# Delta rule of a hybrid decoder block: placing solved blocks on ScalarE, a later fourth product step, exchanged PSUM banks

## The chip, the cores and the metric

One Trainium2 chip, 8 NeuronCores. Every core runs the same program, and the time of a run is that of the slowest core, in microseconds (us) of device time. Engines are named as in the profile: PE is TensorE, DVE is VectorE, ACT is ScalarE, POOL is GpSimd, SP is SyncE (it issues the transfers here). Each engine works through its own instructions in the order written; they meet only at semaphores.

## The reference

The block has two branches over 2048 tokens. The change lies in branch A, the gated delta rule with 4 heads of 128. Cut to what matters here:

```python
L = jnp.where(strict, jnp.einsum('bhnid,bhnjd->bhnij', k_beta, k) * decay, 0.0)
t_inv = lax.linalg.triangular_solve(eye + L, jnp.broadcast_to(eye, L.shape),
                                    left_side=True, lower=True, unit_diagonal=True)
u = jnp.einsum('bhnij,bhnje->bhnie', t_inv, v_beta)
w = jnp.einsum('bhnij,bhnjd->bhnid', t_inv, k_beta * jnp.exp(g)[..., None])
def step(S, inp):
    w_c, u_c, qd_c, a_c, kd_c, gl_c = inp
    v_new = u_c - jnp.einsum('bhcd,bhde->bhce', w_c, S)
    ...
    S = S * jnp.exp(gl_c)[..., None, None] + jnp.einsum('bhcd,bhce->bhde', kd_c, v_new)
```

So for each head and chunk a unit lower triangular matrix is inverted, and then a state S is carried through the chunks one after the other.

## The kernel before, in words

The kernel has phases one after the other: projections and convolutions, the delta rule (`phase_delta`, the one changed), attention, output. Every core does the whole delta rule, in float32, with chunks of 128 tokens: 16 chunks, in 4 passes of 4 chunks (`Q` = 4), 4 heads (`STREAMS`) each. A pass has 16 matrices of 128x128. Two passes are a group (`PER` = 2), so group 0 holds passes 0 and 1 and group 1 holds passes 2 and 3, 32 matrices each. The order of all work is written out by hand, engine by engine.

**Preparation.** For pass n, TensorE makes decays and key products in four PSUM banks (`psB` for even n, `psA` for odd), ScalarE takes the exponentials, and VectorE's `products(n)` multiplies the two into `LT` (four 128x512 instructions, L1135). ScalarE's `gather(n)` then copies the 32x32 diagonal blocks out of `LT` into `dl_rows` (four copies); it waits for all four products of its pass.

**Solve.** VectorE transposes the gathered blocks of a group (`blocks_in`), and solves all 128 blocks of 32x32 at once by 30 steps of substitution, two instructions each (L1152, L1154). `blocks_out` transposes the solved blocks into the compact tiles `Xc` (L1160) and `Yc` (L1161), and six copies place them in the large zeroed tiles: two into `X` (L1167), four into `Y[g]` (L1169).

**Level steps.** From 32 to 64 to 128 by block inversion, per pass n: TensorE `level5_first` (needs `Xc`), ScalarE copies the result to `T5` (`dl_T` in the profile); TensorE `level5` (needs `T5`, `Yc`), ScalarE copies it to `X` and `Y` (three copies, semaphore `s_y5c`); TensorE `level6_first` (needs these and the blocks in `X`), ScalarE copies it to `T6` (`dl_Lg`); TensorE `level6`, ScalarE copies it to `Y` (`s_y6c`). TensorE does each step for both passes of the group before the next step, and so did ScalarE:

```python
def levels(g):
    for step in (level5_first, level5, level6_first, level6):
        for n in range(g * PER, (g + 1) * PER):
            step(n)
```

Results of the first halves land in `psA`, of the second halves in `psB` (`level_banks`).

**Scan.** `state(t)` for the 16 chunks: per head, TensorE KS (L1318, into `psA[i]`), VectorE `residual` (L1177), TensorE V (L1324, needs Y), ScalarE `vn`, TensorE (L1337), VectorE S (L1182). Chunks 0 to 7 use group 0; in their course VectorE solves group 1 (nine of its 30 substitutions ahead of chunk 0, the others three at a time between `residual` and S). Then come group 1's level steps, then chunks 8 to 15. Transfers for the queries and for attention are issued by SP when TensorE's `level6` has been done (`s_y6`).

The order on ScalarE is: prepare 0 and 1, gather 0 and 1, prepare 2 and 3, gather 2, gather 3, level steps of group 0, scan.

Of the kernel before, what the change touches and what calls it, by code (L numbers as in the profile page):

```python
# [873 lines left out]
def phase_delta(nc, k, ins, a_s, qa_s, z_s, q_s, k_s, v_s):  # L874
# [27 lines left out]
    with ExitStack() as ctx:  # L902
# [53 lines left out]

        def level_banks(n):

            return (psA, psB), 2 * (n % PER)

        @block.sync
        def _(sp):
# [70 lines left out]
        @block.scalar  # L1033
        def _(act):
            def copy(dst, src, scale=1.0):
                return nc.scalar.activation(dst, src, ACT.Copy, scale=scale)

            def prepare(n):
                for i in STREAMS:
                    act.wait_ge(s_dt, upto(n, i))  # L1040
                    nc.scalar.activation(flat(LT[group(n)][:, span(n, i), :]), ps(n)[i][:, :], ACT.Exp).then_inc(s_d, 1)
                for i in STREAMS:
                    act.wait_ge(s_tk, upto(n, i))
                    copy(KT_[:, n, i].rearrange("p q t -> p (q t)"), ps(n)[i][:, :]).then_inc(s_kt, 1)

            def gather(n):
                act.wait_ge(s_lt, upto(n))
                if n >= PER:
                    act.wait_ge(s_in, group(n))
                for b in range(P // BLK):  # L1050
                    copy(rows_in[quad(b), span(n), :], LT[group(n)][quad(b), span(n), quad(b)]).then_inc(s_rows, 1)

            def level5_first(n):
                (a, _), j = level_banks(n)
                act.wait_ge(s_t5, n + 1)
                copy(T5[quad(1), n % PER, :], a[j][quad(1), :])
                copy(T5[quad(3), n % PER, :], a[j + 1][quad(3), :]).then_inc(s_t5c, 1)

            def level5(n):
                (_, b), j = level_banks(n)  # L1060
                g = group(n)
                act.wait_ge(s_y5, n + 1)
                copy(X[quad(1), span(n), 0:BLK], tiles32(b[j][quad(1), :]), -1.0)
                copy(Y[g][quad(2), span(n), quad(3)], tiles32(b[j + 1][quad(2), :]), -1.0)
                copy(Y[g][quad(0), span(n), quad(1)], tiles32(b[j][quad(0), :]), -1.0).then_inc(s_y5c, 1)

            def level6_first(n):
                (a, _), j = level_banks(n)
                act.wait_ge(s_t6, n + 1)
                for h in range(2):  # L1070
                    last = copy(T6[highest, n % PER, h * NB:(h + 1) * NB], a[j + h][highest, :])
                last.then_inc(s_t6c, 1)

            def level6(n):
                (_, b), j = level_banks(n)
                g, k0 = group(n), n % PER * PK
                act.wait_ge(s_y6, n + 1)
                for h in range(2):
                    last = copy(Y[g][lowest, k0 + h * PK // 2:k0 + (h + 1) * PK // 2, highest], tiles64(b[j + h][lowest, :]), -1.0)
                last.then_inc(s_y6c, 1)  # L1080

            def levels(g):
                for step in (level5_first, level5, level6_first, level6):
                    for n in range(g * PER, (g + 1) * PER):
                        step(n)

            def state(t):
                for i in STREAMS:
                    act.wait_ge(s_pv, t * HEADS + i + 1)
                    copy(vn[:, i], bankV(i), 1.0 if own(t) else k.erest[:, i, t:t + 1]).then_inc(s_vn, 1)  # L1090
                if own(t):
                    for i in STREAMS:
                        act.wait_ge(s_o, (t - TT + OT) * HEADS + i + 1)
                        copy(oS[:, i, t - TT + OT], bankO(i)).then_inc(s_oc, 1)
                if t == LAST * Q:
                    for i in STREAMS:
                        act.wait_ge(s_tq, i + 1)
                        copy(QT[:, i].rearrange("p j c t -> p (j c t)"), psB[i][:, :]).then_inc(s_qt, 1)

            prepare(0)  # L1100
            prepare(1)
            gather(0)
            gather(1)
            prepare(2)
            prepare(3)
            gather(2)
            gather(3)
            levels(0)
            for t in range(EARLY):
                state(t)  # L1110
            levels(1)
            for t in range(EARLY, TT):
                state(t)
            for i in STREAMS:
                act.wait_ge(s_oc, OT * HEADS)
                nc.scalar.activation(sq[:, i], oS[:, i], ACT.Square).then_inc(s_sq, 1)
            for i in STREAMS:
                act.wait_ge(s_oz, i + 1)
                copy(hi[:, i], flat(oz[:, i])).then_inc(s_hi, 1)

        @block.vector
        def _(dve):
# [6 lines left out]
            def products(n):  # L1129
                for i in STREAMS:  # L1130
                    dve.wait_ge(s_g, upto(n, i))
                    if n == LAST:
                        dve.wait_ge(s_di, i + 1)
                    lt = flat(LT[group(n)][:, span(n, i), :])
                    nc.vector.tensor_tensor(lt, ps(n)[i][:, :], lt, ALU.mult).then_inc(s_lt, 1)  # L1135
# [20 lines left out]
            def blocks_out(g):  # L1156
                dve.wait_ge(s_fwd, 2 * (g + 1) * STEPS)
                if g:
                    dve.wait_ge(s_y5, PER)
                nc.vector.transpose(Xc[:, :, :].rearrange("p k j -> p j k"), T[:, :, :].rearrange("p i j -> p j i")).then_inc(s_out, 1)  # L1160
                nc.vector.transpose(Yc[:, :, :].rearrange("p k i -> p i k"), T[:, :, :]).then_inc(s_out, 1)  # L1161
                dve.wait_ge(s_out, 2 * (g + 1))
                dve.wait_ge(s_zero, 2 + g)
                if g:
                    dve.wait_ge(s_t6, PER)
                for b in range(2):
                    nc.vector.tensor_copy(X[quad(b), :, quad(b)], Xc[quad(b), :, :]).then_inc(s_place, 1)  # L1167
                for b in (2, 3, 0, 1):
                    nc.vector.tensor_copy(Y[g][quad(b), :, quad(b)], Yc[quad(b), :, :]).then_inc(s_place, 1)  # L1169

            def residual(t):
                n, q = t // Q, t % Q
# [14 lines left out]
            for j in range(1, STEPS + 1):  # L1187
                substitute(0, j)
                if j == 10:
                    products(2)  # L1190
                if j == 20:
                    products(3)
            blocks_out(0)
            dve.wait_ge(s_neg, 1)
            dve.wait_ge(s_state, 1)
            blocks_in(1)
# [34 lines left out]
        def _(pe):  # L1231
# [25 lines left out]
            def level5_first(n):  # L1257
                (a, _), j = level_banks(n)
                g, k0 = group(n), n % PER * PK
                if n % PER == 0:  # L1260
                    pe.wait_ge(s_out, 2 * g + 1)
                for m in range(PK):
                    c = slice(m * BLK, (m + 1) * BLK)
                    nc.tensor.matmul(a[j][quad(1), c], LT[g][quad(0), k0 + m, quad(1)], Xc[quad(0), k0 + m, :], start=True, stop=True)
                    last = nc.tensor.matmul(a[j + 1][quad(3), c], LT[g][quad(2), k0 + m, quad(3)], Xc[quad(2), k0 + m, :], start=True, stop=True)
                last.then_inc(s_t5, 1)

            def level5(n):
                (_, b), j = level_banks(n)
                g, k0 = group(n), n % PER * PK  # L1270
                pe.wait_ge(s_t5c, n + 1)
                if n % PER == 0:
                    pe.wait_ge(s_out, 2 * g + 2)
                for m in range(PK):
                    c = slice(m * BLK, (m + 1) * BLK)
                    t, y = T5[quad(1), n % PER, c], Yc[quad(1), k0 + m, :]
                    nc.tensor.matmul(b[j][quad(1), c], y, t, start=True, stop=True)
                    nc.tensor.matmul(b[j + 1][quad(2), c], T5[quad(3), n % PER, c], Yc[quad(3), k0 + m, :], start=True, stop=True)
                    last = nc.tensor.matmul(b[j][quad(0), c], t, y, start=True, stop=True)
                last.then_inc(s_y5, 1)  # L1280
# [29 lines left out]
            def state(t):  # L1310
                n, q = t // Q, t % Q
                g = group(n)
                for i in STREAMS:
                    if t == 0:
                        pe.wait_ge(s_state, 1)
                    else:
                        pe.wait_ge(s_S, t * HEADS - HEADS + i + 1)
                    nc.tensor.matmul(bankKS(i), KT_[:, n, i, q, :], S[:, i], start=True, stop=True).then_inc(s_ks, 1)  # L1318
# [745 lines left out]
```

## Time and profile before

| | |
|---|---|
| median of 3 runs | 883.27 us (882.33 to 883.83) |
| profiled execution | 884.2 us |
| its span on the slowest core (core 2) | 882.5 us |
| spans of the 8 cores | 877.6 to 882.5 us |
| busy share of the span: PE, DVE, ACT, POOL | 89%, 58%, 40%, 18% |
| mean granted TensorE clock of the cores | 0.930 to 0.940 |

The span runs from the first to the last instruction of one core; the execution's own time is 1.7 us longer. Shares are means over phases with different limits. The delta phase takes from 529 to 713 us of the span, and the two stretches that the change touches are around 580 to 615 us (group 0) and 648 to 675 us (group 1).

### The profile page before, as it was taken

What the parts mean: (1) busy time and instruction counts of PE and PEld (TensorE: products, weight loads), DVE (VectorE), ACT (ScalarE), POOL (GpSimd) and SP (SyncE); (2) the same over time, 40 slices, a digit from 0 to 9 for tenths busy, and PEclk for the clock granted to TensorE, in tenths of its full rate; (3) what the DMA queues carried; (4) which work ended last, traced back from release to release, by engine and by line L of the source; (5) the groups of instructions that cost most, each with busy time, mean ns of one, the idle gap of its engine ahead of it and who ended that gap; (6) DMA issues with size and microseconds to landing.
All of it is one profiled execution on the core that took longest, in us unless ns stands there. A gap on an engine that the chain in (4) does not pass through costs nothing. (4 is left out here: it accounts for less than half of the span.)

```text
span 882.5 us, 14178 instructions; the slowest of 8 cores (877.6 to 882.5 us)
## 1 busy us (share of the span) xinstructions
PE 786.4 (89%) x5546; PEld 697.6 (79%) x5546; DVE 510.4 (58%) x1026; ACT 355.3 (40%) x781; POOL 160.9 (18%) x163
## 2 busy tenths in 40 slices
PE   4999999999869999999999998929779959998597
PEld 3899988888658887888888887929779936777596
DVE  4554543333526777655555543796962658887681
ACT  5555532212323343333333334724233447774440
POOL 1000002822201121110000007400100033444330
PEclk9899999999979999999999999965976969999699
DMA  7543423333261344545355348301114979630351
GB/s 218 187 122 108 97 61 120 84 84 95 73 143 48 76 110 110 129 106 145 91 143 137 91 125 219 74 1 43 55 50 86 220 153 285 135 103 7 118 168 49
DMA packets 132706, 98.64 MB, mean 112 GB/s; under 512 B 14240, under 2 KB 120736, under 8 KB 132512
## 3 DMA queue, kind: packets, MB, share of 16 engines
q1 hardware_dynamic: 132640, 97.74, 42.2%
q8 instruction: 44, 0.72, 0.4%
q14 instruction: 22, 0.18, 0.1%
HBM read 70.98 MB, written 26.74 MB: 111 GB/s over the span
## 5 line engine op out<-in xcount | busy, mean ns | idle before, releaser
L58 PE MATMUL ap_ps<-ap_w_hi,h_hi 128*128 128x260 f32 (+1 forms) x400 | 133.6, 334 | 6.0 <-DVE ap_w_lo L425 4.5
L60 PE MATMUL ap_ps<-ap_w_hi,h_lo 128*128 128x260 f32 (+1 forms) x400 | 130.7, 327 | 0.0
L59 PE MATMUL ap_ps<-ap_w_lo,h_hi 128*128 128x260 f32 (+1 forms) x400 | 130.1, 325 | 0.0
L764 DVE SCALAR_TENSOR_TENSOR cp_acc<-cp_ps,taps,cp_acc 128x512 f32<-128x512 f32 (+2 forms) x96 | 72.0, 750 | 71.1 <-ACT cp_acc L700 68.9
L58 PE MATMUL cp_ps<-h_hi,cp_kv_hi 128*128 128x512 f32 x256 | 101.8, 397 | 6.1 <-DVE cp_kv_lo L753 6.1
L59 PE MATMUL cp_ps<-h_lo,cp_kv_hi 128*128 128x512 f32 x256 | 100.6, 393 | 0.0
L60 PE MATMUL cp_ps<-h_hi,cp_kv_lo 128*128 128x512 f32 x256 | 100.4, 392 | 0.0
L58 PEld LDWEIGHTS ap_ps<-ap_w_hi,h_hi 128*128 128x128 f32 x400 | 76.6, 191 | 12.8 <-DVE ap_w_lo L425 5.1
L60 PEld LDWEIGHTS ap_ps<-ap_w_hi,h_lo 128*128 128x128 f32 x400 | 76.4, 191 | 6.4
L59 PEld LDWEIGHTS ap_ps<-ap_w_lo,h_hi 128*128 128x128 f32 x400 | 76.7, 192 | 5.9
L58 PE MATMUL cp_ps_own<-h_hi,cp_own_hi 128*128 128x256 f32 (+1 forms) x224 | 65.5, 292 | 3.4 <-DVE cp_own_lo L753 3.4
L59 PE MATMUL cp_ps_own<-h_lo,cp_own_hi 128*128 128x256 f32 (+1 forms) x224 | 63.2, 282 | 0.0
L60 PE MATMUL cp_ps_own<-h_hi,cp_own_lo 128*128 128x256 f32 (+1 forms) x224 | 63.2, 282 | 0.0
L58 PEld LDWEIGHTS cp_ps<-h_hi,cp_kv_hi 128*128 128x128 f32 x256 | 48.6, 190 | 15.8 <-DVE cp_kv_lo L753 6.5
L700 ACT ACTIVATE cp_acc<-cp_ps,taps 128x512 f32<-128x512 f32 x32 | 22.0, 687 | 90.5 <-PE cp_ps L60 90.5
L60 PEld LDWEIGHTS cp_ps<-h_hi,cp_kv_lo 128*128 128x128 f32 x256 | 48.5, 189 | 10.5
L59 PEld LDWEIGHTS cp_ps<-h_lo,cp_kv_hi 128*128 128x128 f32 x256 | 48.6, 190 | 9.2
L708 ACT ACTIVATE cp_silu<-cp_acc 128x512 f32<-128x512 f32 (+1 forms) x36 | 21.9, 608 | 84.2 <-DVE cp_acc L764 84.2
L1628 ACT ACTIVATE at_E<-at_psS,at_negm 128x512 f32<-128x512 f32 (+1 forms) x64 | 42.5, 671 | 12.8 <-DVE at_negm L1682 12.5
L344 POOL TENSOR_TENSOR ap_rs<-ap_ss,minus_half 128x8 f32<-128x8 f32 x18 | 29.5, 1637 | 97.0 <-DVE ap_ss L481 97.0
L58 PEld LDWEIGHTS cp_ps_own<-h_hi,cp_own_hi 128*128 128x128 f32 x224 | 42.6, 190 | 4.3 <-DVE cp_own_lo L753 4.3
L449 DVE SCALAR_TENSOR_TENSOR h_lo<-ap_psT,norm_w_sb,h_hi 128x128 fp32r<-128x128 f32 x128 | 34.6, 344 | 18.2 <-ACT h_hi L380 18.2
(261 smaller groups left out, 1788.0 us busy)
## 6 DMA issues: line engine op xcount, KB each, us to landing
w_stage<-in_w_in SPq DMA_DIRECT2D x48, 512.0 KB, 4.9
ap_x_ring<-in_x SPq DMA_DIRECT2D x16, 512.0 KB, 4.1
k_s<-ap_x_ring SPq DMA_DIRECT2D x32, 256.0 KB, 2.8
a_s<-cp_out_t SPq DMA_DIRECT2D x32, 256.0 KB, 3.3
early_keys<-k_s SPq DMA_DIRECT2D x12, 512.0 KB, 22.4
v_s<-ap_v_out SPq DMA_DIRECT2D x16, 256.0 KB, 2.5
dl_K<-a_s SPq DMA_DIRECT2D x16, 256.0 KB, 5.7
dl_V<-a_s SPq DMA_DIRECT2D x16, 256.0 KB, 4.7
```

What stands on the lines that cost most here:

```text
L58: nc.tensor.matmul(out, w_hi, x_hi, start=first, stop=False)
L59: nc.tensor.matmul(out, w_hi, x_lo, start=False, stop=False)
L60: return nc.tensor.matmul(out, w_lo, x_hi, start=False, stop=last)
L344: nc.gpsimd.tensor_tensor(rs[:, m % 2], ss[:, m % 2], k.minus_half[:, 0:2 * HEADS], ALU.pow).then_inc(s_rs, 1)
L449: last = nc.vector.scalar_tensor_tensor(h_lo[:, c, t * P:(t + 1) * P], psT[:, b, i * P:(i + 1) * P], k.norm_w[:, c:c + 1], h, ALU.mult, AL ...
L700: nc.scalar.activation(acc[:, v % 2, 0:turn.width], bank(turn), ACT.Copy, scale=taps[:, tap_tile(turn), TAPS - 1:TAPS]).then_inc(s_tap3, 1)
L708: nc.scalar.activation(silu[:, v % 2, 0:turn.width], acc[:, v % 2, 0:turn.width], ACT.Silu).then_inc(s_silu, 1)
L764: nc.vector.scalar_tensor_tensor(part, bank(turn, back, start), taps[:, tap_tile(turn), TAPS - 1 - back:TAPS - back], part, ALU.mult, ALU. ...
L1628: nc.scalar.activation(E[:, b % EBUF, comp, c * NB:c * NB + width(b, c)], psS[:, x % S_RING, comp, 0:width(b, c)], ACT.Exp, bias=negm[:, b ...
```

## The change

Five edits. (1) The six placing copies of each group leave VectorE (`blocks_out`) and go to ScalarE, as a new function `place` between the copies of the level steps. (2) `products(3)` moves from after the 20th substitution of group 0 to after its two transpositions. (3) In group 0 the banks of the level steps are exchanged: first halves in `psB`, second halves in `psA`. (4) TensorE waits at `level5_first` and `level5` until the products that read these banks are done. (5) TensorE's first KS waits for the copies out of `level6`, since these now read the `psA` banks that KS writes.

```diff
         def level_banks(n):
-            return (psA, psB), 2 * (n % PER)
+            return ((psA, psB) if group(n) else (psB, psA)), 2 * (n % PER)
...
+            def place(g, tile, compact, blocks):
+                if tile is X:
+                    act.wait_ge(s_out, 2 * g + 1)
+                    act.wait_ge(s_zero, 2)
+                    if g:
+                        act.wait_ge(s_t6, PER)
+                else:
+                    act.wait_ge(s_out, 2 * g + 2)
+                    act.wait_ge(s_zero, 2 + g)
+                for b in blocks:
+                    copy(tile[quad(b), :, quad(b)], compact[quad(b), :, :]).then_inc(s_place, 1)
+
             def levels(g):
-                for step in (level5_first, level5, level6_first, level6):
-                    for n in range(g * PER, (g + 1) * PER):
+                first, second = g * PER, g * PER + 1
+                level5_first(first)
+                place(g, X, Xc, (0,))
+                level5_first(second)
+                place(g, X, Xc, (1,))
+                place(g, Y[g], Yc, (2, 3))
+                level5(first)
+                level5(second)
+                place(g, Y[g], Yc, (0, 1))
+                for step in (level6_first, level6):
+                    for n in (first, second):
                         step(n)
...
                 if g:
                     dve.wait_ge(s_y5, PER)
+                    dve.wait_ge(s_place, 6 * g)
...
-                dve.wait_ge(s_out, 2 * (g + 1))
-                dve.wait_ge(s_zero, 2 + g)
-                if g:
-                    dve.wait_ge(s_t6, PER)
-                for b in range(2):
-                    nc.vector.tensor_copy(X[quad(b), :, quad(b)], Xc[quad(b), :, :]).then_inc(s_place, 1)
-                for b in (2, 3, 0, 1):
-                    nc.vector.tensor_copy(Y[g][quad(b), :, quad(b)], Yc[quad(b), :, :]).then_inc(s_place, 1)
...
-                if j == 20:
-                    products(3)
             blocks_out(0)
+            products(3)
...
                 if n % PER == 0:
+                    pe.wait_ge(s_lt, upto(LAST - 1))
                     pe.wait_ge(s_out, 2 * g + 1)
...
                 if n % PER == 0:
+                    pe.wait_ge(s_lt, upto(LAST))
                     pe.wait_ge(s_out, 2 * g + 2)
...
                     if t == 0:
                         pe.wait_ge(s_state, 1)
+                        pe.wait_ge(s_y6c, i * PER // HEADS + 1)
```

The order on ScalarE from the gathering of passes 2 and 3 to the end of group 0's level steps, before (`dl_T` is T5, `dl_Lg` is T6):

```order
L1036 ACTIVATE dl_rows<-dl_LT 32x512 x8
L1036 ACTIVATE dl_T<-dl_psA 32x512 x4
L1036 ACTIVATE dl_X<-dl_psB 32x16x32
L1036 ACTIVATE dl_Y<-dl_psB 32x16x32 x2
L1036 ACTIVATE dl_X<-dl_psB 32x16x32
L1036 ACTIVATE dl_Y<-dl_psB 32x16x32 x2
L1036 ACTIVATE dl_Lg<-dl_psA 64x512 x4
```

and the same place after the change:

```order
L1036 ACTIVATE dl_rows<-dl_LT 32x512 x8
L1036 ACTIVATE dl_T<-dl_psB 32x512 x2
L1036 ACTIVATE dl_X<-dl_Xc 32x32x32
L1036 ACTIVATE dl_T<-dl_psB 32x512 x2
L1036 ACTIVATE dl_X<-dl_Xc 32x32x32
L1036 ACTIVATE dl_Y<-dl_Yc 32x32x32 x2
L1036 ACTIVATE dl_X<-dl_psA 32x16x32
L1036 ACTIVATE dl_Y<-dl_psA 32x16x32 x2
L1036 ACTIVATE dl_X<-dl_psA 32x16x32
L1036 ACTIVATE dl_Y<-dl_psA 32x16x32 x2
L1036 ACTIVATE dl_Y<-dl_Yc 32x32x32 x2
L1036 ACTIVATE dl_Lg<-dl_psB 64x512 x4
```

Four placing copies now stand ahead of the first copy out of `level5`, and two behind the last; the eight gathering copies stand where they stood, ahead of them all. Group 1 has the same order.

VectorE at the 20th substitution of group 0, before:

```order
L1152 TENSOR_TENSOR dl_term<-dl_A,dl_T 128x220
L1154 TENSOR_TENSOR dl_T<-dl_T,dl_term 128x11x20
L1135 TENSOR_TENSOR dl_LT<-dl_psA,dl_LT 128x512 x4
L1152 TENSOR_TENSOR dl_term<-dl_A,dl_T 128x210
L1154 TENSOR_TENSOR dl_T<-dl_T,dl_term 128x10x21
```

VectorE at the end of group 0's solve, from its last substitution to the start of group 1, before:

```order
L1154 TENSOR_TENSOR dl_T<-dl_T,dl_term 128x30
L1160 STREAM_TRANSPOSE dl_Xc<-dl_T 128x32x32
L1161 STREAM_TRANSPOSE dl_Yc<-dl_T 128x32x32
L1167 COPY dl_X<-dl_Xc 32x32x32 x2
L1169 COPY dl_Y<-dl_Yc 32x32x32 x4
L1139 STREAM_TRANSPOSE dl_A<-dl_rows 128x1024
```

and after the change:

```order
L1175 TENSOR_TENSOR dl_T<-dl_T,dl_term 128x30
L1182 STREAM_TRANSPOSE dl_Xc<-dl_T 128x32x32
L1183 STREAM_TRANSPOSE dl_Yc<-dl_T 128x32x32
L1156 TENSOR_TENSOR dl_LT<-dl_psA,dl_LT 128x512 x4
L1160 STREAM_TRANSPOSE dl_A<-dl_rows 128x1024
```

The six copies are gone, and the four products of pass 3 stand in their place, behind the transpositions rather than ahead of the last ten substitutions.

## Rows read from the trace of the kernel before

**Rows 1.** The page's first line: the span of the profiled core.
```profile
span 882.5 us, 14178 instructions; the slowest of 8 cores (877.6 to 882.5 us)
```

**Rows 2.** VectorE, group 0's solve: start us, duration, work, count [idle before].
```profile
580.39 2.48 DVE L1135 TENSOR_TENSOR dl_LT<-dl_psA,dl_LT 128x512 f32<-128x512 f32 x4
582.78 0.37 DVE L1152 TENSOR_TENSOR dl_term<-dl_A,dl_T 128x210 f32<-128x210 f32 x1
...
589.40 1.99 DVE L1160 STREAM_TRANSPOSE dl_Xc<-dl_T 128x1024 f32<-128x1024 f32 x1
591.30 1.89 DVE L1161 STREAM_TRANSPOSE dl_Yc<-dl_T 128x1024 f32<-128x1024 f32 x1
593.23 1.40 DVE L1167 COPY dl_X<-dl_Xc 32x1024 f32<-32x1024 f32 x2
594.66 2.83 DVE L1169 COPY dl_Y<-dl_Yc 32x1024 f32<-32x1024 f32 x4
...
605.81 0.37 DVE L1154 TENSOR_TENSOR dl_T<-dl_T,dl_term 128x198 f32<-128x198 f32 x1
613.40 1.56 DVE L1177 SCALAR_TENSOR_TENSOR dl_V<-dl_psA,dl_neg_eg,dl_V 128x128 f32<-128x128 f32 x4 [7.22 <-PE dl_psA L1318]
```

**Rows 3.** ScalarE over group 0's level steps, the same columns.
```profile
582.90 2.58 ACT L1036 ACTIVATE dl_rows<-dl_LT 32x512 f32<-32x512 f32 x4 [8.64 <-DVE dl_LT L1135]
593.41 1.19 ACT L1036 ACTIVATE dl_T<-dl_psA 32x512 f32<-32x512 f32 x2 [7.93 <-PE dl_psA L1265]
595.12 1.19 ACT L1036 ACTIVATE dl_T<-dl_psA 32x512 f32<-32x512 f32 x2 [0.52 <-PE dl_psA L1265]
596.66 0.59 ACT L1036 ACTIVATE dl_X<-dl_psB 32x512 f32<-32x512 f32 x1 [0.35 <-PE dl_psB L1279]
597.26 1.19 ACT L1036 ACTIVATE dl_Y<-dl_psB 32x512 f32<-32x512 f32 x2
...
612.60 1.07 ACT L1036 ACTIVATE dl_Y<-dl_psB 64x512 f32<-64x512 f32 x2 [2.34 <-PE dl_psB L1302]
```

**Rows 4.** TensorE by line, group 0: durations ns, first and last start.
```profile
L1279 PE MATMUL dl_psB<-dl_Yc,dl_T x64: 236/236/258, 594.7 to 598.9; 32*32 32x32 f32 x64
L1290 PE MATMUL dl_psA<-dl_X,dl_LT x64: 311/311/365, 599.0 to 605.8; 64*64 64x64 f32 x64
L1302 PE MATMUL dl_psB<-dl_Y,dl_Lg x64: 311/311/365, 605.5 to 612.3; 64*64 64x64 f32 x64
```

**Rows 5.** TensorE in order of time, group 0's first scan step.
```profile
612.50 2.07 PE L1318 MATMUL dl_psA<-dl_S,dl_KT 128*128 128x128 f32 x8
```

**Rows 6.** ScalarE in order of time over group 1's level steps.
```profile
652.06 1.19 ACT L1036 ACTIVATE dl_T<-dl_psA 32x512 f32<-32x512 f32 x2 [4.61 <-PE dl_psA L1265]
653.76 1.19 ACT L1036 ACTIVATE dl_T<-dl_psA 32x512 f32<-32x512 f32 x2 [0.52 <-PE dl_psA L1265]
656.67 0.59 ACT L1036 ACTIVATE dl_X<-dl_psB 32x512 f32<-32x512 f32 x1 [1.72 <-PE dl_psB L1279]
```

**Rows 7.** TensorE by source line, group 1's first step of level 6.
```profile
L1290 PE MATMUL dl_psA<-dl_X,dl_LT x64: 311/311/365, 659.7 to 666.4; 64*64 64x64 f32 x64
```

**Rows 8.** VectorE in order of time, its first work after group 1's solve.
```profile
674.04 1.56 DVE L1177 SCALAR_TENSOR_TENSOR dl_V<-dl_psA,dl_neg_eg,dl_V 128x128 f32<-128x128 f32 x4 [17.65 <-PE dl_psA L1318]
```

**Rows 9.** ScalarE's groups of copies by form: busy us, mean ns of one.
```profile
L693 ACT ACTIVATE cp_own_hi<-w_stage 128x1024 fp32r<-128x1024 f32 x28 | 29.3, 1045 | 4.5 <-PE cp_ps_own L60 4.5
...
L373 ACT ACTIVATE ap_squares<-ap_x_ring 128x1024 bf16<-128x1024 f32 x16 | 17.5, 1096 | 5.4 <-DMA ap_x_ring<-in_x 5.4
```

**Rows 10.** Stretches: us, TensorE busy (instructions), granted clock, DMA share, GB/s.
```profile
599.00:606.00 7.00, 7.00 (x75) 0.50 0.01 4
...
616.00:617.00 1.00, 1.00 (x8) 0.58 0.89 230
...
651.00:652.00 1.00, 1.00 (x50) 0.50 1.11 315
660.00:667.00 7.00, 7.00 (x72) 0.50 0.00 0
```
## Prediction, written before the changed kernel ran

> **What bounds the kernel now.** I first took the span and the profiled execution's own time: 882.5 us [rows 1] and, from the table, 884.2. The execution lies 0.93 us above the median of the runs, 883.27, so I make the sum against 884.2 and take 0.93 off at the end. The mean shares say nothing about this change, which touches some 60 us, so I went to the order of time in those stretches.
>
> VectorE first, since the change takes work away from it. At the end of group 0's solve it makes the two transpositions, places the blocks until 597.5, starts group 1 and runs out of work at 606.18 (the last of its nine substitutions). Then it stands idle for 7.22 us, until TensorE's first KS gives it the first residual at 613.40 [rows 2]. In group 1 it is idle for 17.65 us, until 674.04 [rows 8]. So in both groups VectorE is early, and something else is late.
>
> That something is the chain between TensorE and ScalarE. The transposition to `Xc` lets `level5_first` start; ScalarE copies its results from 593.41 and 595.12, then copies the first `level5` results from 596.66 (0.59 + 1.19 us), and is done with them at 598.45 [rows 3]. TensorE issues `level5` until 598.9, `level6_first` from 599.0 to 605.8, `level6` to 612.3 [rows 4], and KS at 612.50 [rows 5]: 13.5 us from the first `level6_first` to KS with no gap. ScalarE waits before nearly each of its copies. Who sets the end is therefore: whatever starts `level6_first`, and behind it TensorE.
>
> **What is removed from VectorE** is 1.40 + 2.83 us of copies, from 593.23 to the next transposition [rows 2]. I cost this at nothing gained: the idle 7.22 and 17.65 us take it. The products of pass 3 go on costing VectorE their 2.48 us, only later.
>
> **What moves, group 0.** Without products(3) among the substitutions, all behind them comes earlier by 582.78 - 580.39 = 2.39 us. The transpositions start at 587.01 and 588.91, and what follows them, at 593.23 before, starts at 590.84 [rows 2]. There now stand the four products, 2.48 us: they end at 593.32.
>
> Here the order on ScalarE decides. Its gathering of pass 3 waits for these four products, and all copies of the level steps stand behind it. Before, it waited 8.64 us and went ahead in the middle of the substitutions, at 582.90, 0.03 us after the products' end [rows 2, 3]. Now it starts at 593.35 and takes 2.58 us, to 595.93. The first `T5` copy, at 593.41 before, starts there, 2.5 us later, although `Xc` was there 2.39 us sooner: TensorE's early `level5_first` results lie waiting. Nobody else is slowed by the later gathering: VectorE's next transposition needs it, and started at about 597.5 before, so it starts 1.5 us earlier still.
>
> **What is added to ScalarE.** A placing copy is 32 partitions by 1024 elements, SBUF to SBUF, and ScalarE has not done one before. The nearest by length are its 128x1024 copies from SBUF, 1.045 us, and the squares of the same length, 1.096 [rows 9]. Below stands a 32x512 copy of half the length, 0.59 us [rows 3]. A 32x512 gathering copy, between SBUF tiles in strided pieces, takes 2.58 / 4 = 0.645, and so 0.05 more than the 32x512 copy from PSUM. I take 1.06, close to the full-length copies, with 0.59 and 1.10 as ends.
>
> Between the first `T5` copies and the first `level5` copies there now stand four of these. From 595.93: T5 of pass 0, 1.19, to 597.12; one X block, 1.06, to 598.18; T5 of pass 1, 1.19, to 599.37; X, 1.06, to 600.43; two Y blocks, 2.12, to 602.55; the three `level5` copies of pass 0, 1.78, to 604.33. TensorE's `level5` of pass 0 has had its T5 since 597.12 and took about 2 us per pass [rows 4], so it is not what they wait for. `level6_first` starts at 604.4 rather than 599.0: **+5.4 us**. Behind it ScalarE copies pass 1 (1.78) and two Y blocks (2.12) until 608.2; TensorE ends the first pass of `level6_first` at 604.4 + 3.4 = 607.8, so its copy comes 0.4 us late, and the second pass (until 611.2) covers that. The other 13.5 us run as before.
>
> **The new wait at KS.** KS of heads 0 and 1 waits for pass 0's `level6` copies, long done. Heads 2 and 3 wait for pass 1's: 612.60 + 1.07 = 613.67 by the old clock [rows 3]. KS of head 2 is the fifth of eight matmuls in 2.07 us from 612.50 [rows 5], so it stood at about 613.4: **+0.3 us**. Behind it on TensorE are all V products, and VectorE's residuals wait for it. From there VectorE works through chunks 0 to 7 as before, only later, and the transfers that `s_y6` releases shift with the rest.
>
> The swapped banks and the two waits for products cost nothing: `level5_first` needs pass 2's products, done twenty substitutions earlier, and `level5` needs pass 3's, at 593.32, which its T5 at 597.12 outlasts.
>
> **Group 1.** No gathering stands in the way here, and the solve ends as before. From 652.06 [rows 6]: 1.19 + 1.06 + 1.19 + 1.06 + 2.12 + 1.78 = 8.40, to 660.46. `level6_first` started at 659.7 [rows 7], held by TensorE's own `level5`, whose input for pass 1 comes at 655.50 rather than 654.95, still ahead of 656.67, when pass 0 was ready. So **+0.8 us**.
>
> **Sum:** 5.4 + 0.3 + 0.8 = +6.5 us. 884.2 + 6.5 = 890.7 for an execution like the profiled one, 889.8 for the median. With placing copies of 1.10 the two groups add 0.16 each: +6.8. With 0.59, group 0 loses 4 x 0.47 = 1.9 less, and group 1 nothing: 3.5 + 0.3 = +3.8.
>
> **The clock.** TensorE ran at half its clock (granted 0.50, the 1.2 GHz level) all through the level steps of both groups, though it was recorded busy for the whole of 599 to 606 and 660 to 667, and came back only at 616 to 617, after the first scan products [rows 10]. It had fallen in group 1 at 651, behind a short gap. I expect the same after. The Trainium skill ("TensorE: Matmul & The Clock Gate", "What's actually happening") says that activity releases the throttle; by that, 13.5 us of gapless matmuls ought to get the full clock back, and the chain could be up to half shorter. The rows speak against it in this kernel: busy 7.00 of 7.00 us stayed at 0.50.
>
> **Rivals.**
> - *ScalarE places cheaply.* A copy on 32 partitions costs as little as its half: +3.8, 887.1. For it only that the 32x512 copy is short; against it, that the 1024-element copies take 0.45 us more than it. 0.08.
> - *The clock comes back later.* The pause ahead of KS of heads 2 and 3 breaks up the products at which it rose, and the next ones run at half speed once more. Three groups of eight, like the 2.07 us of [rows 5], lose at most half each, 3.1 us; I take 1.5: 891.3, at most 892.9. 0.09.
> - *Faster: TensorE keeps its full clock in the level steps.* 13.5 us at twice the clock lose up to 6.75 in each group: 889.8 - 13.5 = 876.3. It decides from 6.5 us of saving, one group at its best. Against it stands 0.50 through every level step shown [rows 10]. 0.03.
> - *Faster: VectorE was the late one after all,* and each group gives back its copies, about 4.3 us: 883.27 - 8.6 = 874.7. It would have to run over 7.22 and 17.65 us later than its rows show. 0.01.
> - *No change:* the later start is swallowed further on, 883.3. In chunks 0 to 7 VectorE has 21 substitutions to do between its scan steps whenever they start, so they cannot take up a delay; I see no slack. 0.04.
> - The forecast as summed: 0.75, its own range 888.3 to 891.0.
>
> **Numbers.** Forecast 889.8. The range runs from 886.5 (cheap placing, 887.1, less the half us by which runs differ) to 892.2 (clock later); outside it remain the cases without loss, 0.08, and the tails. Two tenths of a per cent, 1.8 us, is about what a measurement of this kernel can tell from no change. Faster 0.04, same 0.04, slower 0.92.
>
> **What would show it.** In the changed kernel's trace: the four gathering copies directly ahead of the first T5 copy, and a wait of ScalarE for VectorE's products that ends near 593.3; T5 near 595.9; placing copies of about 1.06 us; `level6_first` near 604.4 in group 0 and 660.5 + 5.7 in group 1; VectorE's idle time ahead of the first residual longer by some 7 us. If the gathering runs ahead of the transpositions, or if placing takes 0.6 us, the sum fails at that term. If the granted clock is near 1 in the level steps, the rival of the clock is true.

## The result, and the profile after

The changed kernel took 890.35 us (median of 4 runs, 889.76 to 890.61), the one before 882.97 (4 runs): ratio 1.0078, 95% interval 1.0058 to 1.0097. It is slower by 7.4 us where 6.5 were forecast, and the forecast of 889.8 is 0.55 us off. In a second series (5 runs, against 19 of the kernel before) the ratio was 1.0061 (1.0046 to 1.0077). Some executions of either kernel are some per cent longer, with a lower granted clock on the cores of one die; they are left out of all times and ratios here.

The page of the profiled execution (890.61 us):

```profile
span 888.6 us, 14189 instructions; the slowest of 8 cores (878.3 to 888.6 us)
```

In this execution core 2 reached the gathering of pass 2 at 573.31 us, 1.64 later than in the profile of before (571.67); to compare a start below with the rows of before, take 1.64 off. VectorE at the end of group 0's solve, to be held against [rows 2] (start, duration, work, count, [idle before]):

```profile
588.76 1.97 DVE L1182 STREAM_TRANSPOSE dl_Xc<-dl_T 128x1024 f32<-128x1024 f32 x1
590.62 1.89 DVE L1183 STREAM_TRANSPOSE dl_Yc<-dl_T 128x1024 f32<-128x1024 f32 x1
592.37 2.45 DVE L1156 TENSOR_TENSOR dl_LT<-dl_psA,dl_LT 128x512 f32<-128x512 f32 x4
597.56 1.93 DVE L1160 STREAM_TRANSPOSE dl_A<-dl_rows 128x1024 f32<-128x1024 f32 x1 [2.75 <-ACT dl_rows L1036]
...
605.87 0.37 DVE L1175 TENSOR_TENSOR dl_T<-dl_T,dl_term 128x198 f32<-128x198 f32 x1
620.41 0.71 DVE L1191 SCALAR_TENSOR_TENSOR dl_V<-dl_psA,dl_neg_eg,dl_V 128x128 f32<-128x128 f32 x2 [14.17 <-PE dl_psA L1334]
```

The transposition comes 2.3 us earlier. VectorE runs out of work 1.6 us earlier, its first residual comes 5.4 us later, and so its idle time ahead of that grows from 7.22 to 14.17 us. ScalarE over the same stretch, to be held against [rows 3]:

```profile
594.85 2.58 ACT L1036 ACTIVATE dl_rows<-dl_LT 32x512 f32<-32x512 f32 x4 [18.95 <-DVE dl_LT L1156]
597.46 1.19 ACT L1036 ACTIVATE dl_T<-dl_psB 32x512 f32<-32x512 f32 x2
598.67 1.05 ACT L1036 ACTIVATE dl_X<-dl_Xc 32x1024 f32<-32x1024 f32 x1
599.75 1.19 ACT L1036 ACTIVATE dl_T<-dl_psB 32x512 f32<-32x512 f32 x2
600.96 1.06 ACT L1036 ACTIVATE dl_X<-dl_Xc 32x1024 f32<-32x1024 f32 x1
602.04 2.13 ACT L1036 ACTIVATE dl_Y<-dl_Yc 32x1024 f32<-32x1024 f32 x2
604.20 0.59 ACT L1036 ACTIVATE dl_X<-dl_psA 32x512 f32<-32x512 f32 x1
604.79 1.19 ACT L1036 ACTIVATE dl_Y<-dl_psA 32x512 f32<-32x512 f32 x2
...
607.81 2.13 ACT L1036 ACTIVATE dl_Y<-dl_Yc 32x1024 f32<-32x1024 f32 x2
609.97 1.08 ACT L1036 ACTIVATE dl_Lg<-dl_psB 64x512 f32<-64x512 f32 x2
```

This is the mechanism of group 0 in one view. ScalarE waits 18.95 us for VectorE's products, gathers, and from there to the T6 copy there is not one bracket, so no wait: it has become the limit. Before, nearly every batch of copies (not every copy) had one, for TensorE. TensorE by line, to be held against [rows 4] and [rows 7]; the first row is group 0's first half of level 6, the second its second half, the third group 1's first half:

```profile
L1305 PE MATMUL dl_psB<-dl_X,dl_LT x64: 311/311/364, 606.0 to 612.8; 64*64 64x64 f32 x64
L1317 PE MATMUL dl_psA<-dl_Y,dl_Lg x64: 311/311/365, 612.5 to 619.3; 64*64 64x64 f32 x64
L1305 PE MATMUL dl_psA<-dl_X,dl_LT x64: 311/311/364, 667.3 to 674.0; 64*64 64x64 f32 x64
```

`level6_first` starts at 606.0 - 1.64 = 604.4, where it stood at 599.0, and runs as long as before. Group 1 on ScalarE, against [rows 6], again without a wait between its T5 and its `level5` copies:

```profile
658.68 1.19 ACT L1036 ACTIVATE dl_T<-dl_psA 32x512 f32<-32x512 f32 x2 [4.97 <-PE dl_psA L1279]
...
663.26 2.13 ACT L1036 ACTIVATE dl_Y<-dl_Yc 32x1024 f32<-32x1024 f32 x2
665.41 0.59 ACT L1036 ACTIVATE dl_X<-dl_psB 32x512 f32<-32x512 f32 x1
```

Stretches of the changed kernel on this core (us, TensorE busy, granted clock, DMA share, GB/s): the level steps of both groups again ran at the lower level, and behind group 0 the clock came back after the first scan products, as in [rows 10].

```profile
606.00:612.00 6.00, 5.97 (x56) 0.50 0.00 1
612.00:618.00 6.00, 6.00 (x63) 0.50 0.01 3
...
622.00:623.00 1.00, 1.00 (x8) 0.64 0.85 254
623.00:624.00 1.00, 1.00 (x10) 1.00 0.96 263
...
674.00:681.00 7.00, 7.00 (x69) 0.50 0.01 2
```

### The profile page after: what moved, and what is told of

Read it like the earlier page. It is cut to its first block and busy times, and to the rows that moved or that the text cites. A ratio compares the mean times of both kernels' runs of the same rounds, so it can differ in the third digit from the quotient of the medians.

```text
span 888.6 us, 14189 instructions; the slowest of 8 cores (878.3 to 888.6 us)
## 1 busy us (share of the span) xinstructions
PE 783.9 (88%) x5546; PEld 695.4 (78%) x5546; DVE 501.4 (56%) x1014; ACT 367.3 (41%) x793; POOL 160.7 (18%) x163
## 5 line engine op out<-in xcount | busy, mean ns | idle before, releaser
L764 DVE SCALAR_TENSOR_TENSOR cp_acc<-cp_ps,taps,cp_acc 128x512 f32<-128x512 f32 (+2 forms) x96 | 72.0, 750 | 71.7 <-ACT cp_acc L700 69.4
```

The lines of the kernel that those rows point to most:

```text
L764: nc.vector.scalar_tensor_tensor(part, bank(turn, back, start), taps[:, tap_tile(turn), TAPS - 1 - back:TAPS - back], part, ALU.mult, ALU. ...
```

## The experiments

The time of a run is that of the slowest of eight cores, and the cores come to the delta phase up to 10 us apart, so single microseconds drown in it. I therefore read one more thing from each profile: on all eight cores, the starts of certain ScalarE copies, and of TensorE's `level6_first` of group 0, after the start of pass 0's gathering, and of these the median. (What was expected of "The changed kernel again" calls this start pass 2's gathering; that comes 19.7 us later on every core.) "Output copies" is the start of the first one. This ruler begins behind everything that differs between cores ahead of the change. It rests on one profile per row: two profiles of the same kernel differ by 0.3 us at most up to chunk 2, but by up to 0.9 at chunk 8 and 0.8 at the output copies. Ratios are against runs of the kernel before from the same series. The last column is what the runs' list of core spans gives: the mean over the eight cores and over all runs counted, less the same of the kernel before; its standard error is 0.3 to 0.4 us (0.65 for "products back", with four runs). For the first row there are not enough core spans of the kernel before.

| kernel | T5, group 0 | `level6_first`, group 0 | vn, chunk 0 | vn, chunk 2 | vn, chunk 8 | output copies | ratio (95%) | mean of the cores, us |
|---|---|---|---|---|---|---|---|---|
| before | 41.5 | 47.5 | 63.5 | 74.0 | 123.8 | 159.2 | 1 | 0 |
| changed | 43.9 | 52.5 | 68.9 | 78.4 | 129.3 | 164.1 | 1.0078 (1.0058 to 1.0097) | – |
| changed again | 43.9 | 52.5 | 69.0 | 78.6 | 130.0 | 164.5 | 1.0061 (1.0046 to 1.0077) | +5.6 |
| products back | 41.6 | 50.2 | 66.6 | 76.9 | 127.4 | 162.7 | 1.0059 (1.0044 to 1.0074) | +4.0 |
| placing alone | 41.5 | 50.1 | 66.1 | 76.2 | 127.4 | 162.1 | 1.0036 (1.0023 to 1.0050) | +3.2 |
| late products, banks | 43.9 | 49.6 | 66.1 | 75.9 | 125.9 | 160.8 | 1.0028 (1.0014 to 1.0042) | +2.1 |
| gathering behind | 39.3 | 47.9 | 64.3 | 74.1 | 125.3 | 160.0 | 1.0020 (1.0001 to 1.0039) | +1.0 |
| same, placing on VectorE | 39.3 | 46.0 | 62.5 | 72.2 | 122.1 | 157.5 | 0.9987 (0.9974 to 1.0000) | -1.3 |
| banks alone | 41.6 | 47.5 | 64.0 | 74.1 | 123.6 | 159.1 | 1.0006 (0.9983 to 1.0028) | +0.4 |
| level-5 banks only | 39.3 | 45.5 | 61.5 | 71.8 | 121.5 | 156.3 | 0.9990 (0.9969 to 1.0011) | -1.8 |
| the same again | 39.3 | 45.5 | 61.5 | 71.7 | 122.4 | 157.1 | 0.9956 (0.9937 to 0.9975) | -2.6 |
| queries later | 41.5 | 47.6 | 63.7 | 72.5 | 122.7 | 157.3 | 0.9980 (0.9957 to 1.0002) | -1.5 |
| both | 39.3 | 45.3 | 61.4 | 70.2 | 120.1 | 154.7 | 0.9958 (0.9936 to 0.9979) | -4.0 |

**The changed kernel again.** No edit.

> The changed kernel once more, nothing left out, to see how much of its loss is the delta phase's and how much is which core happens to be slowest. From the gathering of pass 2 to the last copy of the delta rule's output the first profile of it took 163.7 to 165.2 us on the eight cores, against 156.9 to 160.2 before, some 5 us more in the middle. If that is all, the mean over the cores is some 5 us above before and the slowest core 5 to 7 us (888 to 890). Rival: a loss of 2 us outside the delta phase as well; then the mean over the cores is 7 us up and the other phases of the trace are longer.

The delta phase is 5.3 us longer than before (164.5 against 159.2), in the first profile 4.9. Ratios of 1.0078 and 1.0061 make 6.9 and 5.4 us, so the slowest core loses 0.1 to 2 us more than the phase shows. The intervals are 1.7 and 1.4 us wide to either side, and do not tell these apart. The mean of the cores does better: +5.6 us, what the phase shows and not the 7 of the rival. No other phase shows a loss: on core 2, from the output copies to the end, the changed kernel took 170.6 us and the one before 171.3.

**Products back.**

```diff
+                if j == 20:
+                    products(3)
             blocks_out(0)
-            products(3)
```

> The changed kernel with the products of pass 3 back after the 20th substitution; placing stays on ScalarE, banks stay exchanged. Theory (one serial chain on ScalarE, in which the late gathering costs 2.5 us and the placing the rest): the first T5 copy is back where it stood in the kernel before, level6_first of group 0 starts 2.9 us late, group 1 1.0 us late, KS 0.3: +4.2 us against before, about 887, and 2.4 less than the changed kernel. Rival G (the late gathering is the whole loss): +0 against before, 883. Rival P (placing is the whole loss, ScalarE being idle when it gathers): as slow as the changed kernel, 890.

T5 is back (41.6), and `level6_first` is 2.7 us late, where 2.9 were expected. Output copies: +3.5 us against before, 1.4 to 1.8 less than the changed kernel, where 2.4 were expected: at chunk 0 they are 2.3, and most of the rest goes between chunks 1 and 2 (below). The time (+0.59%, from four runs) lies above the 4.2 us expected, but its interval holds them, and by itself it does not tell this kernel from the changed one, as rival P would have it; the mean of the cores is +4.0. ScalarE shows the placing as the reason:

```profile
594.76 1.19 ACT L1036 ACTIVATE dl_T<-dl_psB 32x512 f32<-32x512 f32 x2 [8.03 <-PE dl_psB L1280]
595.98 1.06 ACT L1036 ACTIVATE dl_X<-dl_Xc 32x1024 f32<-32x1024 f32 x1
...
601.51 0.59 ACT L1036 ACTIVATE dl_X<-dl_psA 32x512 f32<-32x512 f32 x1
```

It waits once, for TensorE's first result, and then 6.75 us pass until the first `level5` copy; in [rows 3] they are 3.25.

**Placing alone.** The new `place` and the new order of `levels` on the kernel before; banks and products stay.

> The kernel before with only the placing moved to ScalarE; no exchange of banks, no later products. Theory: as with the products back, less the wait at KS: +3.9 us, about 886.8, of which 2.9 in group 0 and 1.0 in group 1. Rival P: +7 us, 890. Rival G: 0.

`level6_first` +2.6, output copies +2.9, time +0.36%, mean of the cores +3.2: less than the 3.9 expected; 0.4 us of it came back between chunks 1 and 2 (below). Between this and the last experiment lie 0.5 us at chunk 0's vn: the wait at KS.

**Late products and banks, placing on VectorE.** `blocks_out(0)` calls `products(3)` between the transpositions and the six copies.

> The changed kernel with placing back on VectorE, in group 0 behind the late products; banks exchanged. Theory: T5 starts 2.4 us later than before, level6_first of group 0 2.3 us later, KS 0.3, nothing in group 1: +2.6 us, about 885.6. Rival G: +7 us, 890. Rival P: 0, 883.

T5 +2.4, `level6_first` +2.1, chunk 0 +2.5, the time +0.28% and the mean of the cores +2.1; at the output copies +1.5 are left, again by what came back between chunks 1 and 2. With the one before it refutes both rivals G and P: each half of the change costs by itself, and neither costs all.

**Gathering behind.** On ScalarE, the changed kernel with:

```diff
             gather(2)
-            gather(3)
...
                 level5(second)
+                if g == 0:
+                    gather(3)
-                place(g, Y[g], Yc, (0, 1))
-                for step in (level6_first, level6):
-                    for n in (first, second):
-                        step(n)
+                for n in (first, second):
+                    level6_first(n)
+                place(g, Y[g], Yc, (0, 1))
+                for n in (first, second):
+                    level6(n)
```

> The changed kernel with pass 3's gathering moved on ScalarE from ahead of the first T5 copy to behind group 0's last level5 copy, and the last two Y blocks placed behind the T6 copies. Nothing else. Theory: the first T5 copy starts 2.4 us earlier than in the kernel before, four placing copies then eat that, level6_first of group 0 starts 0.5 us late, KS 0.4, group 1 1.3: +2.2 us against before (0.25%), and 3 to 4 us less than the changed kernel. Rival (not ScalarE's order but the exchanged banks, or VectorE's late start on group 1, costs the time): as slow as the changed kernel, +5 to +7.

This takes 4.1 us off the changed kernel (164.1 to 160.0) and leaves +0.8 in the phase, +0.20% in the time, less than the 2.2 expected: chunk 0 is 0.8 late, and what group 1 loses came back elsewhere (below). T5 comes at 39.3, so 2.2 of the 2.4 us by which `Xc` is early do arrive once nothing stands ahead; the four placing copies then eat them, and `level6_first` is 0.4 late, 4.6 earlier than in the changed kernel. Two moves were made, the gathering and the last two Y blocks, but those stand behind `level5` in either order, so the 4.6 us are the gathering's. Nothing but the order on ScalarE was changed, so the rival falls.

**The same with placing on VectorE.** `levels(0)` in the old order, with `gather(3)` behind `level5`.

> The kernel with late products and exchanged banks, placing on VectorE, and pass 3's gathering behind group 0's level5 copies. Theory: T5 starts 2.4 us earlier than before; level5 then waits for the products of pass 3 until 593.3 on the old clock and level6_first starts 1.5 us early; KS takes 0.5 back: -1.0 us against before. Rival (VectorE becomes the late one, since group 1's solve now starts behind the later gathering): its nine substitutions end after KS, and the kernel is no faster than before or slower by some 2 us.

`level6_first` -1.5 and chunk 0 -1.0, both as expected, output copies -1.7. The time (0.9987) points the same way, at the edge of its interval, and the mean of the cores is -1.3. VectorE did not become the late one, but little is left: it idles 1.05 us ahead of the first residual, where it idled 7.65 in the middle of the cores before.

**Banks alone.** Edits 3 to 5 on the kernel before.

> The kernel before with the banks of group 0 exchanged and the waits that this needs; nothing moved. Theory: +0.3 to +0.5 us, all of it at KS, which can't be told from no change in the times but shows in the trace as a later first vn copy. Rival: the exchange itself costs 2 us or more.

`level6_first` +0.0, chunk 0 +0.5, gone by chunk 2; nothing in the time.

**Level-5 banks only.** The last but one, with `level5_first` and `level5` alone on exchanged banks:

```diff
+        def level5_banks(n):
+            return ((psA, psB) if group(n) else (psB, psA)), 2 * (n % PER)
...
                 pe.wait_ge(s_t5c, n + 1)
+                if not g:
+                    pe.wait_ge(s_lt, upto(LAST, j + 1))
...
-                    pe.wait_ge(s_lt, upto(LAST))
...
-                        pe.wait_ge(s_y6c, i * PER // HEADS + 1)
```

> The version that the theory points to: products of pass 3 behind the transpositions, its gathering behind group 0's level5 copies, placing on VectorE, banks exchanged for the level5 steps alone (so that KS needs no wait), and each level5 pass waiting for the two heads' products that read its banks. Theory: level6_first of group 0 starts 2.7 us earlier than before, nothing is given back at KS: -2.7 us, 0.3%. Rival: VectorE's nine substitutions or the T6 copies behind the gathering become what is waited for, and under 1 us is left.

> The version that the theory points to, once more and unchanged, on another stretch of runs: its delta phase was 2.9 us shorter than before in the middle of the cores. If that is its gain, 2 to 4 us below before again (0.2 to 0.4%). Rival: nothing (within 0.2%).

The phase is 2.9 and 2.1 us shorter than before. The first series could not tell this in the time (0.9990), the second could: 0.9956; the mean of the cores is -1.8 and -2.6. `level6_first` and chunk 0 gain 2.0 rather than 2.7: TensorE has gaps of its own in `level5`, put down to "issue" (1.1 us on the profiled core of the second run, 0.6 on that of the kernel before), which are part of the difference.

**Queries later.** GpSimd's four products with the queries wait for chunk 7:

```diff
             pool.wait_ge(s_q, 2 * HEADS * 16)
+            pool.wait_ge(s_S, EARLY * HEADS)
```

> The kernel before, in which GpSimd's four products with the queries wait until the scan has done chunk 7, so that none of them lies beside VectorE's substitutions. It tests why the changed kernel got back about 1 us between chunks 1 and 2. Theory (a substitution takes some 0.7 us beside GpSimd's products and 0.4 without): the first vn copies of chunks 1 and 2 are 5.2 us apart rather than 6.3, and the delta phase is 1.0 us shorter; the time falls by 1 us, hardly to be told. Rival (the 1 us has to do with TensorE's clock): the distance stays at 6.3.

> The version that the theory points to, with the query products later as well. Theory: both gains add up: delta phase 3.9 us shorter than before, time 3 to 4 us below it (0.4%). Rival: the query products run into VectorE's or TensorE's work later, and nothing is gained over the version without this.

From chunk 1's vn to chunk 2's there are 6.4 us before (the median of the eight differences), 5.3 in the changed kernel, and 4.6 here, on every core. That is 1.8 us less than before, more than the 1.1 expected, and VectorE's slower instructions explain only part. On core 2 before, four of chunk 1's six run beside GpSimd's products (last section) and cost 1.2 us in all. Behind them TensorE idles, and then its granted clock falls; TensorE on core 2 before, its eight KS products of chunk 2 and the stretches ahead of them and in them:

```profile
623.42 1.91 PE L1318 MATMUL dl_psA<-dl_S,dl_KT 128*128 128x128 f32 x8 [2.50 <-DVE dl_S L1182]
620.00:621.00 1.00, 0.92 (x8) 1.00 0.00 0
...
624.00:625.00 1.00, 1.00 (x7) 0.50 0.00 0
```

and in the changed kernel:

```profile
630.32 1.26 PE L1334 MATMUL dl_psA<-dl_S,dl_KT 128*128 128x128 f32 x8 [1.95 <-DVE dl_S L1196]
631.00:632.00 1.00, 1.00 (x10) 1.00 0.00 0
```

Before, these products took 1.9 to 2.1 us in place of 1.26, at a granted 0.50 (1.2 GHz), on six of the eight cores, which have distances of 6.3 to 6.7 us; the other two have 5.8 and 5.9. In the changed kernel they took longer on one core, 1.57 (distance 6.0; the others 5.2 to 5.5), with the queries later on none. The 4.6 us and what the slower instructions take beyond 0.40 each account for every core at the full clock within 0.1 us; on the six others 0.8 to 1.0 us are left over. So the theory and its rival, TensorE's clock, are both at work: the rival's forecast, 6.3, fell, because without the slower instructions TensorE idles 1.34 us there, and its clock stayed at 1.00 on every core.

The whole phase gains 1.9 us, more than the 1.0 expected, but at the output copies a single profile is good for 0.8 only; the time (0.9980) does not tell it from no change, the mean of the cores gives -1.5. With the level-5 banks the phase gains 4.5 and is the shortest of all. In the time that version beats the kernel before (0.9958, 0.9936 to 0.9979), and with it the changed one, but cannot be told from the level-5 banks alone, which gave 0.9956 in the same series; by the mean of the cores it is 1.4 us shorter than those, with a standard error of 0.4.

## Why the prediction was right

- **Nothing gained on VectorE:** right; its idle time grew from 7.22 to 14.17 us.
- **The late gathering:** the first T5 copy was expected 2.5 us late and is 2.4 late; moving the gathering behind `level5` took 4.6 us off the start of `level6_first`, 4.1 off the phase.
- **A placing copy of 1.06 us:** measured 1.05 to 1.06, or 2.13 for two. The rival of the cheap copy is out.
- **`level6_first` +5.4 us in group 0:** on core 2 604.4 against 599.0, as forecast; in the middle of the cores +5.0, since core 2 was the earliest there before (47.1 on the ruler, the others up to 47.9).
- **KS +0.3:** measured 0.44. From the first KS to the first vn there are 2.98 us in every kernel with this wait and 2.54 in every one without, on all cores.
- **Group 1 +0.8:** on core 2 +1.0 (667.3 - 658.68 = 8.6, against 659.7 - 652.06 = 7.6). In the middle of the cores it is +1.5 from T5 to chunk 8 (23.1 to 24.6): the time before varied by core, from 21.8 on core 5 to 24.8 on core 6, while now ScalarE's fixed 8.5 us set it everywhere.
- **"From there VectorE works through chunks 0 to 7 as before", "I see no slack":** wrong by 1.0 us, in the other direction. Of 5.4 us lost at chunk 0, 4.4 are left at chunk 2. In the mean of the cores the slowed instructions of chunk 1 cost 1.06 us before and 0.70 now; the other 0.6 is the clock, which fell ahead of chunk 2's vn on six cores before and on one now. Why fewer instructions are slowed is open: GpSimd started 0.85 us behind chunk 1's residual on core 2 before and 0.01 now, and the wait at KS does delay the scan and not the queries, but in "products back", with the same wait, GpSimd started 1.0 to 1.3 us behind on four cores and within 0.1 of it on the others. Why the clock fell on one core and not on another is open too: before, TensorE idled 2.2 to 2.5 us ahead of chunk 2's KS where it fell, and 2.55 and 2.65 on the two cores where it did not.
- **The clock:** the rival of the full clock in the level steps fails, 0.50 in all of them. The rival of the later return came true without its price: behind the first KS the clock came back after 3.9 us in the middle of the cores before (2.4 to 4.3) and after 5.6 now (3.2 to 6.3; core 2, shown above, is the earliest), but from chunk 0's vn to chunk 1's there are 4.2 us in both.

In the middle of the cores the terms measure 5.0 + 0.4 + 1.5 = 6.9 us, against 6.5. From this 1.0 us came back in chunks 1 and 2, for which the sum has no term, and another 0.4 to 0.6 between chunk 8 and the output copies, where the clock stood at 0.50 for 4.4 us before and for 0.8 and 0.4 in the two profiles of the changed kernel; this differs as much between kernels that are alike there (4.8 with the banks alone, 0.4 with the placing alone), so it is no effect of the change that these runs show. The ruler has +4.9 and +5.3, the mean of the cores +5.6. The time moved by 5.4 to 7.4: it is set by the slowest core, which lay 3.5 us above the mean of the cores in the first four runs, 2.6 in the second series, and 2.9 in the runs of the kernel before beside that. So the mechanism and its terms were right, and that the total came within 0.55 us is in part luck: the sum left out what came back, and in the first four runs the slowest core stood further out.

## What to carry to other kernels

Before moving work from one engine to another, look in the trace at who waits for whom just there: the engine with 7 idle microseconds in the stretch had nothing to gain, and the one whose waits were half a microsecond had no room. And when a step is moved later on one engine, look at what waits for it elsewhere in a fixed order and at what stands behind that: here 2.4 us won on VectorE became 2.4 us lost on ScalarE, and moving four gathering copies behind the ones that TensorE waited for, with the placing left on VectorE, turned the later products into a gain of 1.0 us at chunk 0.

## What was not expected of the hardware

VectorE's two-input instructions of the substitution slow down by some 0.3 us each while GpSimd runs its own two-input products, and these take up to 0.77 us rather than 0.61. VectorE of the kernel before, chunk 1 (GpSimd is busy from 619.16 to 621.97):

```profile
619.35 0.68 DVE L1152 TENSOR_TENSOR dl_term<-dl_A,dl_T 128x234 f32<-128x234 f32 x1
620.07 0.70 DVE L1154 TENSOR_TENSOR dl_T<-dl_T,dl_term 128x234 f32<-128x234 f32 x1
...
622.26 0.41 DVE L1152 TENSOR_TENSOR dl_term<-dl_A,dl_T 128x240 f32<-128x240 f32 x1
```

and with the queries later, the same instructions:

```profile
620.12 0.39 DVE L1153 TENSOR_TENSOR dl_term<-dl_A,dl_T 128x234 f32<-128x234 f32 x1
620.54 0.40 DVE L1155 TENSOR_TENSOR dl_T<-dl_T,dl_term 128x234 f32<-128x234 f32 x1
```

So an engine off the critical path cost this kernel 1.8 us between two chunks by when it ran: some 1.1 directly, and on six cores another 0.8 to 1.0 through the clock of a third engine that was kept waiting.
